# Computing the gMLP gate slices first in the mixer-input projection of a diffusion-trunk step

## Chip, cores and metric

The kernel runs as one program on all 8 cores of one Trainium2 chip, each core with its own share of the tokens and with no exchange between them. The metric is device time in microseconds of the slowest core.

## What is computed

One layer of a hybrid diffusion trunk: a SwiGLU half step, a mixer, a second SwiGLU half step, each with a modulated RMSNorm ahead, and a last RMSNorm. The change lies in the mixer's input, which the reference writes as:

```python
h = rms_norm(x, g) * (1 + scale) + shift
p = h @ w_in                                   # 2048 -> 5 x 1024
q, k, v, u, vg = split(p)
u = gelu(u)
vg = rms_norm(gelu(vg).reshape(.., 8, 128), norm_g)     # norm over each group of 128
s = einsum('gij,bnjgc->bnigc', w_s, vg_chunks) + b_s    # chunks of 128 positions
gated = u * s
```

q, k and v go to attention; `gated` and the attention's output go through w_out. Context keys and values are outputs too (`sk`, `sv`).

## The kernel before, in words

A core works through two groups of tokens, one after the other, with the same code (`run_group`, L521): PH has 512 context tokens of its own and 256 halo tokens that only need k and v; S has 1024 latent tokens. Each group goes through stages that are set apart by barriers of all engines: load and transpose, FFN 1, mixer input (L617 to L721), spatial gating (L726 to L753), attention, mixer output, FFN 2, store. Instructions are added in program order to one stream for each engine (`Sched.add`, L88), and each engine takes its stream in order; waits come from regions read and written. Every kind of instruction is added by a helper, so the trace shows the helper's line: matmuls L255, ScalarE activations L267, VectorE tensor_tensor L270, tensor_scalar L276, reciprocal L289, DMAs L292; only the gate norm's reduce has its own, L713.

**Mixer input.** The 5120 columns of w_in are cut into 20 slabs of 256 columns (1 MB in bf16): slabs 0 to 3 are q, 4 to 7 k, 8 to 11 v, 12 to 15 u, 16 to 19 the v gate (vg). There are four slab buffers `ws`. `wload` (L635) issues a slab's load on the POOL queue: four at the start, and then slab si + 4 after the matmuls of slab si (L695), whose buffer it takes.

The loop over the first 16 slabs (L643) makes q, k and u with the features as rows: for every tile of up to 512 tokens and each half of the slab, 16 matmuls of 512 columns into one of PSUM banks 0 to 3 (`fmb`). v (and in PH k once more, for the output) has the tokens as rows: 16 matmuls of 256 columns for each block of 128 tokens, into banks 4 to 7 (`tmb`). q, k and v are copied out by ScalarE and VectorE in turn; in PH a second copy goes into `ost` (two buffers) and out by a DMA on the SP queue. u goes through `gelu` (L514), five instructions that hand over between the two engines: Square (ScalarE), tensor_scalar and multiply (VectorE), Sigmoid (ScalarE), multiply (VectorE). The last multiply is what frees the bank.

After these 16 slabs come the v-gate slabs 16 to 19 in a loop of their own (L698): for each block `ts` of 128 tokens (4 in PH, 8 in S) two halves of 512 columns, each with 32 matmuls of 256 columns into one bank of 4 to 7 and a gelu, and then one norm over 1024 columns (L712 to L721): Square, reduce over the 8 groups, Sqrt, reciprocal, and two multiplies into `vn`. Sigmoid and Sqrt need different activation tables on ScalarE, and a load of the table (ACT_TABLE_LOAD) stands ahead of each switch.

Then a barrier, and the spatial gating: matmuls of 128 columns that read `vn`, and two VectorE instructions for each bank.

Of the kernel before, what the change touches and what calls it, by code (L numbers as in the profile page):

```python
# [8 lines left out]
AF = mybir.ActivationFunctionType  # L9
ALU = mybir.AluOpType  # L10
# [177 lines left out]
class Builder:  # L188
# [332 lines left out]
    def run_group(self, name, gbase):  # L521
        S = self.S
# [11 lines left out]
        nsub_all, nsub_own = n_all // 128, n_own // 128  # L534
# [3 lines left out]
        hT = self.a_bf(16 * n_all).rearrange("p (c t) -> p c t", c=16)  # L538
# [32 lines left out]
        for ts in range(nsub_all):  # L571
            sb = ts % 2
            tix = ts // 4
            self.dma("sp", stage[sb], xrows(ts), "xst%d" % sb, writes=[("stage", sb)])
            for q in range(4):
                pb = 4 * sb + q
                for r in range(4):
                    dc = 4 * q + r
# [43 lines left out]
        vn = self.a_bf(nsub_own * 1024).rearrange("p (s c) -> p s c", s=nsub_own)  # L622
        gbase2 = self.ptr
        ws = [self.a_bf(4096).rearrange("p (c f) -> p c f", c=16) for _ in range(4)]
        gt1 = [self.a_f32(512) for _ in range(2)]
        gt2 = [self.a_f32(512) for _ in range(2)]
        gv = [self.a_f32(1024) for _ in range(2)]
        gsq = self.a_f32(1024)
        gss = self.a_f32(8)
        gstd = self.a_f32(8)  # L630
        grs = self.a_f32(8)
        ost = [self.a_f32(256) for _ in range(2)]
        Wv = self.w_in.rearrange("(c p) f -> p c f", p=128)

        def wload(si):  # L635
            self.dma("pool", ws[si % 4], Wv[:, :, si * 256:(si + 1) * 256], "ws%d" % (si % 4), writes=[("ws", si % 4)])

        for si in range(4):
            wload(si)
        fmb = [0]  # L640
        tmb = [0]
        gk = [0]
        for si in range(16):  # L643
            typ, w = si // 4, si % 4
            sl = ws[si % 4]
            rs = [("ws", si % 4)]
            if typ in (0, 1, 3):
                ttiles = tiles_all if typ == 1 else tiles_own
                for (c0, n, tix) in ttiles:
                    for cc in range(2):  # L650
                        pb = fmb[0] % 4
                        fmb[0] += 1
                        for dc in range(16):
                            self.mm(self.bank(pb, n), sl[:, dc, cc * 128:(cc + 1) * 128], hT[:, dc, c0:c0 + n],
                                    dc == 0, dc == 15, rs + [("hT", tix, dc)], [("ps", pb)])
                        ch = 2 * w + cc
                        if typ == 0:
                            self.cp(self.evac_engine(), qT[:, ch, c0:c0 + n], self.bank(pb, n), [("ps", pb)], [("qT", ch, tix)])
                        elif typ == 1:
                            if (not isS) and tix == 1:  # L660
                                dstk, wr = self.kT_halo[:, ch, 0:n], [("kTh", ch)]
                            else:
                                dstk, wr = kT[:, ch, c0:c0 + n], [("kT", ch, tix)]
                            self.cp(self.evac_engine(), dstk, self.bank(pb, n), [("ps", pb)], wr)
                        else:
                            k = gk[0] % 2
                            gk[0] += 1
                            self.gelu(self.bank(pb, n), guT[:, ch, c0:c0 + n], n, [("ps", pb)], [("guT", ch, tix)],
                                      gt1[k][:, 0:n], gt2[k][:, 0:n], k)
            if typ in (1, 2):  # L670
                if typ == 1 and isS:
                    subs = []
                elif typ == 1:
                    subs = list(range(4))
                else:
                    subs = list(range(nsub_all))
                for ts in subs:
                    pb = 4 + tmb[0] % 4
                    tmb[0] += 1
                    tix = ts // 4  # L680
                    for dc in range(16):
                        self.mm(self.bank(pb, 256), hT[:, dc, ts * 128:(ts + 1) * 128], sl[:, dc, :],
                                dc == 0, dc == 15, rs + [("hT", tix, dc)], [("ps", pb)])
                    if typ == 2:
                        if (not isS) and ts >= 4:
                            dstv, wr = self.v_halo[:, ts - 4, w * 256:(w + 1) * 256], [("vh", ts - 4, w)]
                        else:
                            dstv, wr = v[:, ts, w * 256:(w + 1) * 256], [("v", ts, w)]
                        self.cp(self.evac_engine(), dstv, self.bank(pb, 256), [("ps", pb)], wr)
                    if (not isS) and ts < 4:  # L690
                        ob = tmb[0] % 2
                        self.cp(self.evac_engine(), ost[ob], self.bank(pb, 256), [("ps", pb)], [("ost", ob)])
                        dst = (self.sk if typ == 1 else self.sv)[ts * 128:(ts + 1) * 128, w * 256:(w + 1) * 256]
                        self.dma("sp", dst, ost[ob], "ost%d" % ob, reads=[("ost", ob)])
            if si + 4 < 20:  # L695
                wload(si + 4)
        gnv = self.gnorm_t
        for ts in range(nsub_own):  # L698
            tix = ts // 4
            k = ts % 2  # L700
            for half in range(2):
                pb = 4 + tmb[0] % 4
                tmb[0] += 1
                for hh in range(2):
                    si = 16 + 2 * half + hh
                    for dc in range(16):
                        self.mm(self.bank(pb)[:, hh * 256:(hh + 1) * 256], hT[:, dc, ts * 128:(ts + 1) * 128],
                                ws[si % 4][:, dc, :], dc == 0, dc == 15,
                                [("ws", si % 4), ("hT", tix, dc)], [("ps", pb)])
                self.gelu(self.bank(pb), gv[k][:, half * 512:(half + 1) * 512], 512, [("ps", pb)], [("gv", k, half)],  # L710
                          gt1[half][:, 0:512], gt2[half][:, 0:512], half)
            self.act(gsq, gv[k], AF.Square, [("gv", k)], [("gsq",)])  # L712
            S.add("dve", lambda h, o=gss, i=gsq: h.tensor_reduce(o, i.rearrange("p (g c) -> p g c", g=8),  # L713
                                                                  mybir.AxisListType.X, ALU.add),
                  reads=[("gsq",)], writes=[("gss",)])
            self.act(gstd, gss, AF.Sqrt, [("gss",)], [("gstd",)], scale=1.0 / 128, bias=self.eps_t)
            self.recip(grs, gstd, [("gstd",)], [("grs",)])
            g3 = gv[k].rearrange("p (g c) -> p g c", g=8)
            self.tt(g3, g3, grs.unsqueeze(2).broadcast_to([128, 8, 128]), ALU.mult,
                    [("gv", k), ("grs",)], [("gv", k)])  # L720
            self.tt(vn[:, ts, :], gv[k], gnv, ALU.mult, [("gv", k), ("gnorm",)], [("vn", ts)])  # L721
        if self.debug and self.debug.get("stop") == name + ":mixin":
            which = self.debug.get("which", "qT")
            return self.dump({"qT": qT, "kT": kT, "v": v, "guT": guT, "vn": vn}[which])
# [12 lines left out]
        for ts in range(nsub_own):  # L737
            tix = ts // 4
            for half in range(2):
                pb = gi % 4  # L740
                k = gi % 2
                gi += 1
                for q in range(4):
                    g = half * 4 + q
# [33 lines left out]
        for half in range(2):  # L778
            self.normmod(mix[:, 8 * half:8 * half + 8, :], mix[:, 8 * half:8 * half + 8, :], tiles_own, 8, 1024,
                         lambda c, tix, half=half: self.gmix_t[:, 8 * half + c:8 * half + c + 1], None,  # L780
                         "mix%d" % half, "mix%d" % half, nt, [6, 7])
        ob = 0
        for i in range(8):
            for (c0, n, tix) in tiles_own:
                for cc in range(2):
                    pb = ob % 4
# [28 lines left out]
        for ts in range(nsub_own):  # L815
            sb = ts % 2
            tix = ts // 4
            for q in range(4):
                pb = 4 * sb + q
                for r in range(4):  # L820
                    dc = 4 * q + r
# [311 lines left out]
```

How the kernel before makes its waits and increments, by code:

```python
                def run(engname, handle):  # L152
                    for (fn, waits, veng, pos) in self.streams[engname]:
                        for (dv, dp) in waits:
                            if dv.startswith("dma:"):
                                handle.wait_ge(sems[dv], 16 * dp)
                            else:
                                handle.wait_ge(sems[dv], cum[dv][dp])
                        if fn is None:
                            continue
                        inst = fn(handle)
                        if veng.startswith("dma:"):
                            inst.then_inc(sems[veng], 16)
                        elif (veng, pos) in self.flag:
                            inst.then_inc(sems[veng], 1)
```

## Time and profile before

| | us |
|---|---|
| median of the runs shown (2) | 5498.04 |
| the two runs | 5426.04 and 5570.04 |
| profiled execution, its own time | 5437.0 |
| its span, slowest core (core 4) | 5435.5 |
| spans of the other cores | 5395.8 to 5424.1 |
| TensorE matmul busy, share of the span | 4491.4, 83% |
| VectorE busy | 2398.2, 44% |
| ScalarE busy | 982.5, 18% |

All times in the rows below are microseconds from the start of the span of the profiled execution's core 4, unless marked ns. PE is TensorE, DVE VectorE, ACT ScalarE, POOL GpSimd, SP SyncE. A busy share is an average over stages that have different limits; the mixer-input stage is some 240 us of the span in PH and some 345 us in S. In the chain of waits, "issue" is time in which an engine waited for nothing that the profile shows.

### The profile page before, as it was taken

The page shows a single profiled execution, that of the slowest core. Times are in us where ns is not written, and L with a number is a line of the kernel's source. Part 1 is how long each engine was busy: PE and PEld are TensorE (multiplying, and loading weights), DVE is VectorE, ACT ScalarE, POOL GpSimd, SP SyncE. Part 2 cuts the span into 40 slices and gives each one's busy share as a digit, 9 for nine tenths or more (in the row PEclk, how much of TensorE's full clock was granted, in tenths as well). Part 3 has the DMA queues.
Part 4 walks back from the last instruction along what each step waited for, and adds up shares of the span by engine and source line. Part 5 has one row for each costly group of instructions (what it writes and reads, how often), then busy time and mean ns, then how long its engine had stood idle before and what let it go on. Part 6 is the DMA issues. An engine that isn't in the chain of part 4 may idle for free.

```text
span 5435.5 us, 62193 instructions; the slowest of 8 cores (5395.8 to 5435.5 us)
## 1 busy us (share of the span) xinstructions
PE 4491.4 (83%) x22796; PEld 1997.4 (37%) x23120; DVE 2398.2 (44%) x3855; ACT 982.5 (18%) x1515; POOL 415.6 (8%) x403
## 2 busy tenths in 40 slices
PE   2198999969568999589999997894776899999996
PEld 2144444426323333233333332363222333333332
DVE  0144444541424544455554455135444354445555
ACT  0110000021331000320000002123885300000003
POOL 1111111100001111000000000100000000000000
PEclk6599999989769999799999998996998899999998
DMA  9999999939359999275555552651115445555531
GB/s 160 123 130 143 144 133 138 135 40 129 48 62 116 133 131 128 98 93 69 64 69 70 70 70 70 86 70 31 45 40 109 62 63 70 70 70 70 70 55 62
DMA packets 665365, 481.06 MB, mean 89 GB/s; under 512 B 8192, under 2 KB 635136, under 8 KB 661488
## 3 DMA queue, kind: packets, MB, share of 16 engines
q0 software_dynamic: 652400, 412.90, 61.7%
q1 hardware_dynamic: 12672, 64.17, 3.4%
q8 instruction: 195, 3.19, 0.2%
q14 instruction: 98, 0.80, 0.1%
HBM read 864.74 MB, written 25.17 MB: 164 GB/s over the span
## 4 chain that ended last, share of the span: by engine, by line
PE 71%; DMA 12%; ACT 6%; issue 6%; DVE 5%; POOL 0%; DVEq 0%; ACTq 0%; SPq 0%; POOLq 0%
PE ps L255 70%; DMA arena<-w_ada 6%; ACT arena L267 6%; DVE arena L270 3%; DMA arena<-w2u 2%; DMA arena<-w_in 1%; PE ps L259 1%; DMA arena<-xs 1%; DVE arena L279 1%; DMA arena<-xp 1%; DMA arena<-w1u 0%; DVE arena L289 0%; ACT L267 0%; DMA ys<-arena 0%; DVE arena L713 0%
## 5 line engine op out<-in xcount | busy, mean ns | idle before, releaser
L255 PE MATMUL ps<-arena 128*128 128x512 bf16 (+3 forms) x22348 | 4417.8, 341 | 798.5 <-DVE arena L270 180.0
L255 PEld LDWEIGHTS ps<-arena 128*128 128x128 bf16 (+1 forms) x22672 | 1928.6, 99 | 3287.2 <-issue 1824.8
L279 DVE SCALAR_TENSOR_TENSOR arena<-ps,arena 128x512 f32<-128x512 f32 (+1 forms) x2512 | 1577.6, 706 | 124.6 <-PE ps L255 124.5
L270 DVE TENSOR_TENSOR arena<-arena,ps 128x512 bf16<-128x512 f32 (+2 forms) x404 | 266.2, 659 | 1793.8 <-PE ps L255 1727.7
L267 ACT ACTIVATE arena<-ps 128x512 bf16<-128x512 f32 (+5 forms) x836 | 450.9, 558 | 3319.1 <-PE ps L255 3310.8
L267 ACT ACTIVATE arena<-arena 128x512 bf16<-128x512 f32 (+10 forms) x493 | 414.0, 871 | 569.1 <-PE ps L255 207.8
L270 DVE TENSOR_TENSOR arena<-arena 128x512 bf16<-128x512 bf16 (+6 forms) x544 | 314.7, 589 | 200.6 <-ACT arena L267 187.5
L289 DVE RECIPROCAL arena<-arena 128x512 f32<-128x512 f32 (+2 forms) x32 | 66.3, 2072 | 335.5 <-ACT arena L267 335.5
L259 PE MATMUL ps<-arena 128*128 128x128 f32 x448 | 73.5, 339 | 137.3 <-ACT arena L267 49.7
L286 DVE CAST arena<-ps 128x512 bf16<-128x512 f32 (+1 forms) x52 | 29.5, 568 | 254.0 <-PE ps L255 241.8
L292 POOL DMA_DIRECT2D arena<-w1d x44 | 30.8, 699 | 1211.2 <-PE ps L255 1211.2
L259 PEld LDWEIGHTS ps<-arena 128*128 128x128 f32 x448 | 68.8, 181 | 142.2 <-issue 142.2
L286 DVE COPY arena<-ps 128x512 f32<-128x512 f32 (+1 forms) x76 | 45.4, 606 | 165.0 <-PE ps L259 90.0
L292 POOL DMA_DIRECT2D arena<-w2d x44 | 30.9, 702 | 1055.8 <-PE ps L255 1055.8
L292 POOL DMA_DIRECT2D arena<-w_ada x72 | 82.9, 1154 | 220.6 <-PE ps L255 218.2
L270 DVE TENSOR_TENSOR arena<-ps,arena 64x256 bf16<-64x256 f32 (+4 forms) x92 | 52.8, 574 | 103.1 <-ACT arena L267 101.0
L292 POOL DMA_DIRECT2D arena<-w_in x40 | 45.9, 1150 | 614.6 <-PE ps L255 376.6
L292 POOL DMA_DIRECT2D arena<-w1g x44 | 51.0, 1159 | 496.2 <-PE ps L255 343.4
L284 ACT CAST arena<-ps 128x256 bf16<-128x256 f32 (+1 forms) x68 | 31.3, 460 | 315.1 <-PE ps L255 271.1
L292 POOL DMA_DIRECT2D arena<-w2g x44 | 51.6, 1173 | 356.2 <-PE ps L255 274.5
L292 POOL DMA_DIRECT2D arena<-w_out x16 | 18.3, 1151 | 648.1 <-DVE arena L270 493.8
L267 ACT ACT_TABLE_LOAD x38 | 48.8, 1283 | 94.8 <-DVE arena L270 39.7
(22 smaller groups left out, 216.0 us busy)
## 6 DMA issues: line engine op xcount, KB each, us to landing
arena<-w_ada POOLq DMA_DIRECT2D x72, 1024.0 KB, 25.2
arena<-w1g POOLq DMA_DIRECT2D x44, 1024.0 KB, 22.3
arena<-w1u POOLq DMA_DIRECT2D x44, 1024.0 KB, 25.2
arena<-w1d POOLq DMA_DIRECT2D x44, 1024.0 KB, 9.9
arena<-w2g POOLq DMA_DIRECT2D x44, 1024.0 KB, 16.4
arena<-w2u POOLq DMA_DIRECT2D x44, 1024.0 KB, 20.8
arena<-w2d POOLq DMA_DIRECT2D x44, 1024.0 KB, 10.3
arena<-w_in POOLq DMA_DIRECT2D x40, 1024.0 KB, 10.7
```

Of the source, the lines that this page charges most:

```text
L255: self.S.add("pe", lambda h: h.matmul(out, lhsT=lhsT, rhs=rhs, start=start, stop=stop), reads=reads, writes=writes)
L259: self.S.add("pe", lambda h: h.transpose(out, in_, ident), reads=reads, writes=writes)
L267: self.S.add("act", lambda h: h.activation(out, in_, func, **kw), reads=reads, writes=writes)
L270: self.S.add(eng, lambda h: h.tensor_tensor(out, in0, in1, op), reads=reads, writes=writes)
L279: self.S.add("dve", lambda h: h.scalar_tensor_tensor(out, in0, scalar, in1, op0, op1), reads=reads, writes=writes)
L284: self.S.add("act", lambda h: h.copy(out, in_), reads=reads, writes=writes)
L286: self.S.add(eng, lambda h: h.tensor_copy(out, in_), reads=reads, writes=writes)
L289: self.S.add("dve", lambda h: h.reciprocal(out, in_), reads=reads, writes=writes)
L292: self.S.add(q, lambda h: h.dma_start(out=out, in_=in_), reads=reads, writes=writes, dma_key=key)
```

## The change

The slabs are taken in another order: 16 to 19 (vg) first, then 12 to 15 (u), then 0 to 11 (q, k, v). `pos` is a slab's place in that order, and picks its buffer. The v-gate loop runs over halves outside and token blocks inside, so one pass uses two slabs for all blocks; gelu and norm are done for each half of 512 columns (4 groups) by themselves. A pass is followed by the loads of the two slabs at `4 + 2 * pr` and `5 + 2 * pr`. Then the loop over the other 16 slabs runs as before. The gate's banks (4 to 7) and u's (0 to 3) stay.

```diff
-        def wload(si):
-            self.dma("pool", ws[si % 4], Wv[:, :, si * 256:(si + 1) * 256], "ws%d" % (si % 4), writes=[("ws", si % 4)])
-        for si in range(4):
-            wload(si)
+        order = [16, 17, 18, 19, 12, 13, 14, 15] + list(range(12))
+        def wload(pos):
+            si = order[pos]
+            self.dma("pool", ws[pos % 4], Wv[:, :, si * 256:(si + 1) * 256], "ws%d" % (pos % 4), writes=[("ws", pos % 4)])
+        for pos in range(4):
+            wload(pos)
...
-        for si in range(16):
+        for pr in range(2):
+            for ts in range(nsub_own):
+                tix = ts // 4
+                k = gi_ % 2
+                gi_ += 1
+                pb = 4 + tmb[0] % 4
+                tmb[0] += 1
+                for hh in range(2):
+                    pos = 2 * pr + hh
+                    for dc in range(16):
+                        self.mm(self.bank(pb)[:, hh * 256:(hh + 1) * 256], hT[:, dc, ts * 128:(ts + 1) * 128],
+                                ws[pos % 4][:, dc, :], dc == 0, dc == 15,
+                                [("ws", pos % 4), ("hT", tix, dc)], [("ps", pb)])
+                gvh = gv[k][:, 0:512]
+                self.gelu(self.bank(pb), gvh, 512, [("ps", pb)], [("gv", k)], gt1[k][:, 0:512], gt2[k][:, 0:512], k)
+                self.act(gsq[:, 0:512], gvh, AF.Square, [("gv", k)], [("gsq",)])
+                S.add("dve", lambda h, o=gss[:, 0:4], i=gsq[:, 0:512]: h.tensor_reduce(
+                    o, i.rearrange("p (g c) -> p g c", g=4), mybir.AxisListType.X, ALU.add),
+                    reads=[("gsq",)], writes=[("gss",)])
+                self.act(gstd[:, 0:4], gss[:, 0:4], AF.Sqrt, [("gss",)], [("gstd",)], scale=1.0 / 128, bias=self.eps_t)
+                self.recip(grs[:, 0:4], gstd[:, 0:4], [("gstd",)], [("grs",)])
+                g3 = gvh.rearrange("p (g c) -> p g c", g=4)
+                self.tt(g3, g3, grs[:, 0:4].unsqueeze(2).broadcast_to([128, 4, 128]), ALU.mult,
+                        [("gv", k), ("grs",)], [("gv", k)])
+                self.tt(vn[:, ts, pr * 512:(pr + 1) * 512], gvh, gnv[:, pr * 512:(pr + 1) * 512], ALU.mult,
+                        [("gv", k), ("gnorm",)], [("vn", ts, pr)])
+            wload(4 + 2 * pr)
+            wload(5 + 2 * pr)
+        for pos in range(4, 20):
+            si = order[pos]
...
-            if si + 4 < 20:
-                wload(si + 4)
...
+            if pos + 4 < 20:
+                wload(pos + 4)
```

The lines left out of the `-` side are the old v-gate loop, L697 to L721 of the code above.

## Rows read from the trace of the kernel before

**Rows 1.** The page: its chain by engine, and its group of table loads.

```profile
PE 71%; DMA 12%; ACT 6%; issue 6%; DVE 5%; POOL 0%; DVEq 0%; ACTq 0%; SPq 0%; POOLq 0%
...
L267 ACT ACT_TABLE_LOAD x38 | 48.8, 1283 | 94.8 <-DVE arena L270 39.7
```

**Rows 2.** Windows of S: busy us of each engine (instructions), PEclk, DMA share, GB/s.

```profile
3417.00:3421.00 4.00, 3.75 (x9) 1.31 (x10) 0.00 (x0) 0.00 (x0) 0.00 (x0) 0.50 1.24 146
...
3652.00:3761.00 109.00, 62.42 (x463) 50.17 (x461) 56.75 (x77) 46.92 (x61) 0.00 (x0) 0.75 0.00 1
```

**Rows 3.** The chain of waits in S: start us, us, what.

```profile
3641.46 0.69 issue
3642.15 9.23 DMA arena<-w_in
...
3665.23 0.43 DVE arena L276
...
3667.82 0.64 ACT arena L267
3668.55 0.44 DVE arena L270
...
3671.19 0.70 DVE arena L270
3671.97 1.07 ACT arena L267
3673.13 1.23 DVE arena L713
...
3676.44 1.24 DVE arena L270
...
3678.91 0.43 DVE arena L276
...
3761.17 0.60 PE ps L255 x4
```

**Rows 4.** Timeline of S, end of u: start us, us, engine, operation [idle before <-releaser].

```profile
3628.13 1.14 POOL L292 DMA_DIRECT2D arena<-w_in  x1 [12.67 <-PE ps L255]
3628.39 1.11 DVE L276 TENSOR_SCALAR arena<-arena 128x512 f32<-128x512 f32 x1 [0.72 <-ACT arena L267]
...
3638.05 0.60 ACT L267 ACTIVATE arena<-ps 128x512 f32<-128x512 f32 x1 [0.81 <-PE ps L255]
...
3641.50 0.60 ACT L267 ACTIVATE arena<-ps 128x512 f32<-128x512 f32 x1 [0.81 <-PE ps L255]
```

**Rows 5.** The chain of waits in PH.

```profile
1392.49 0.69 issue
...
1459.99 0.60 PE ps L255 x4
```

**Rows 6.** Groups of the v-gate part of S: xcount | busy us, mean ns | idle before <-releasers.

```profile
L270 DVE TENSOR_TENSOR arena<-arena,ps 128x512 f32<-128x512 f32 x30 | 20.6, 687 | 22.9 <-ACT arena L267 21.3
...
L270 DVE TENSOR_TENSOR arena<-arena 128x1024 f32<-128x1024 f32 (+1 forms) x16 | 19.6, 1226 | 1.7
L267 ACT ACT_TABLE_LOAD x15 | 19.2, 1283 | 37.0 <-DVE arena L270 25.8 <-DVE arena L713 11.2
L713 DVE TENSOR_REDUCE arena<-arena 128x8 f32<-128x1024 f32 x8 | 9.8, 1220 | 10.0 <-ACT arena L267 10.0
```

**Rows 7.** Timeline: first matmuls of the mixer-input stage in PH and in S.

```profile
1222.10 123.13 PE L255 MATMUL ps<-arena 128*128 128x512 bf16 x843 [38.76 <-DMA arena<-w_in]
...
3417.25 8.11 PE L255 MATMUL ps<-arena 128*128 128x512 bf16 x25 [45.38 <-DMA arena<-w_in]
```

**Rows 8.** Tile w_in, first (min) and second (max) slab of PH, then of S.

```profile
DMA to landing us min/median/max: 11.7/14.7/17.7
...
DMA to landing us min/median/max: 12.1/14.9/17.7
```

**Rows 9.** Tile sv.

```profile
DMA to landing us min/median/max: 1.8/4.7/7.1
```

More of the change, by code:

```diff
@@ L642, in run_group @@
         gk = [0]
-        for si in range(16):
+        gnv = self.gnorm_t
+        gi_ = 0
+        for pr in range(2):
[28 more added lines that the diff above has]
+            si = order[pos]
             typ, w = si // 4, si % 4
-            sl = ws[si % 4]
-            rs = [("ws", si % 4)]
+            sl = ws[pos % 4]
+            rs = [("ws", pos % 4)]
             if typ in (0, 1, 3):
@@ L694, in run_group @@
                         self.dma("sp", dst, ost[ob], "ost%d" % ob, reads=[("ost", ob)])
-            if si + 4 < 20:
-                wload(si + 4)
[L697 to L721, printed above, removed]
+            if pos + 4 < 20:
+                wload(pos + 4)
         if self.debug and self.debug.get("stop") == name + ":mixin":
```

## Prediction

> **What bounds the kernel now.** I read the page's chain first: most of the span is TensorE work, so anything that keeps TensorE waiting is paid in full [rows 1]. The windows by stage come next, because an average hides what the change touches. TensorE opens the mixer-input stage at granted clock 0.50, the lower of its two levels (1.2 of 2.4 GHz); in the v-gate part of group S it is busy for only 62.4 of 109 us, at clock 0.75 [rows 2]. So TensorE does not bound the v-gate part. The chain of waits says what it is: after the last u slice TensorE waits 9.2 us for the slab that was issued only then, and from there a serial exchange between ScalarE and VectorE repeats every 13.68 us (from 3665.23 to 3678.91), one turn for each block of 128 tokens, until the spatial gating starts at 3761.17 [rows 3]. TensorE needs 6.9 us of a turn (64 matmuls of 256 columns, at half the 0.216 us that the u slices' matmuls of 512 take, from 3.45 us for 16 [rows 4]). From the end of u to the start of spatial gating that part takes 3761.17 - 3641.46 = 119.7 us in S, and 1459.99 - 1392.49 = 67.5 us in PH [rows 3, 5].
>
> **What one turn costs after the change.** A turn now holds two gelus of 512 columns and one norm of 1024. Afterwards it holds one gelu and one norm of 512, and there are twice as many. The fixed parts of the norm (two table loads, Sqrt, reciprocal, hand-overs) are paid twice. I take the new turn from the old by subtraction:
> - one gelu leaves: from the first gelu's last multiply to the second's, 3671.19 - 3668.55 = 2.64 us [rows 3];
> - the Square of 1024 columns (1.07) becomes one of 512; the Sigmoid of 512 took 0.64 [rows 3]: -0.43;
> - a VectorE multiply of 1024 takes 1226 ns, one of 512 takes 687: -0.54 for each of the two multiplies, and the same for the reduce (1220 ns at 1024) [rows 6]: -1.62.
>
> 13.68 - 2.64 - 0.43 - 1.62 = 8.99, so 9.0 us a turn. Nothing overlaps from turn to turn: ScalarE and VectorE take their instructions in order, and the next gelu's first VectorE instruction stands behind this norm's last multiply. The table load does not hide either, since its idle time before ends with a VectorE release in 37.0 us of 15 loads [rows 6]. TensorE's 3.45 us (6.9 at half clock) fits into 9.0. The reduce and Square of 512 are not in the trace. Bounds: a 512-column VectorE instruction took as little as 0.43 [rows 3], which gives 8.7; charging both as at 1024 gives 9.0 + 0.54 + 0.43 = 9.95. I stay at 9.0, as every other pair of sizes scales like this.
>
> **The sum for S** (16 turns), from the first matmul, 3417.25 [rows 7]:
> - The first turn needs two slabs. The second slab was issued 1.15 us after the first and landed 17.7 us after its issue, against 12.1 [rows 8]: 6.8 us later. Before, the first slab alone gave 13.8 us of q work (four units of 3.45), which hid that. Then 16 matmuls at clock 0.50 (0.216 each, so 3.5 us), then the first Square (0.60 and 0.1 hand-over) [rows 4]: 11.0.
> - 16 turns of 8.99: 143.8.
> - The first u gelu stands behind them on both engines and frees its bank after table load, Sigmoid and multiply: 2.59 + 0.73 (3665.23 to 3668.55) and 0.69 [rows 3, 6]: 4.0.
> - TensorE meanwhile runs ahead, but u has four banks (0 to 3): four units, 13.8 us, are done under cover, and then it waits. q to u took 3641.46 - 3417.25 = 224.2, with the cold start once; it starts cold again after this wait, so 224.2 - 13.8 = 210.4 remain. The u gelus drain in 2.64 a unit against TensorE's 3.45 (ScalarE waited 0.81 us for TensorE at each unit [rows 4]), so they hold nothing up.
> - The last v copy and the barrier, an estimate: one piece of VectorE as long as a multiply of 512 (0.69) [rows 6] and a hand-over: 0.9.
>
> 11.0 + 143.8 + 4.0 + 210.4 + 0.9 = 370.1, against 3761.17 - 3417.25 = 343.9 now: **+26.2 us**.
>
> **The sum for PH** (8 turns), from 1222.10 [rows 7]: second slab 7.1 us after the first [rows 8], with matmuls and Square 11.3; 8 x 8.99 = 71.9; 4.0; q to u took 1392.49 - 1222.10 = 170.4, less 13.8 is 156.6; 0.9. Together 244.7 against 1459.99 - 1222.10 = 237.9 now [rows 5, 7]: **+6.8 us**.
>
> What is bought stands in these sums too: the waits for the last slab go, as each v-gate slab now has a turn of others before it, and 13.8 us of u run under each chain. That is less than the 9.0 x 2 - 13.68 = 4.3 us that each of the 12 token blocks pays more (51.8 in all).
>
> **What I cost at nothing.** SyncE's stores of v come last before the PH barrier now; they took 1.8 to 7.1 us to land beside the slab loads [rows 9]. In the new order no slab is left to load after the first v slice, and two TensorE units follow the last store, so I add 0; without that cover it is 5. The POOL queue issues the same 20 loads in a group; four of them now fall into the v-gate turns. A VectorE TENSOR_SCALAR beside such an issue took 1.11 instead of 0.43 [rows 4]: at worst 8 x 0.7 = 5.5 us in all, taken as 0 because it must meet that one instruction. Slabs for u and q in PH are consumed every 6.9 us; four are loaded before TensorE resumes, so they stay ahead.
>
> **Total.** +33 us on the profiled execution (5437.0, of which the span is 5435.5): 5470. That execution lies 61 us below 5498.04, the median of two runs which are 144 us apart, and 11 above the lower of them.
>
> **A rule of the Trainium skill weighed.** From the reduce's start to the first multiply 3.31 us pass, and they hold the reduce (1.22) and one load of 1283 ns [rows 3, 6]; 0.8 us is left for Sqrt, reciprocal and hand-overs. The Trainium skill, ScalarE: Activation LUTs, What ACT_TABLE_LOAD costs, puts a switch at the same 1283 ns and a drain of some 1380 ns on top. The row has no room for that drain on this path. By that rule the 24 further switches would cost 33 us more, as an estimate from its figure.
>
> **Rivals.**
> - *The halves cost half* (other side): the fixed parts overlap with the neighbouring turn, for instance by ScalarE loading the Sqrt table while VectorE still reduces. Then a turn is 13.68 / 2 = 6.84, and 24 turns save 51.6 us of my sum: 5437 + 33 - 52 = 5418. It decides from a turn of 9.0 - 33 / 24 = 7.6 us down. For it: ScalarE is busy for only 46.9 of 109 us [rows 2]. Against it: each load stands idle until VectorE releases it. 10 in 100.
> - *Each further switch costs more than its load*: one more load length (1.28 us) for each of the 26 further switches (24, and one into u in each group) is 33 us: 5503. For it: the loads are doubled and nothing covers them; against it: the 3.31 us above. The page of the Trainium skill named above (ScalarE: Activation LUTs) states a surcharge of this kind. 7 in 100.
> - *TensorE hides the chain*: if u, q and k could run on beside it, all idle time of the part would go, 119.7 - 8 x 6.9 = 64 in S and 40 in PH, less 13 for the second slabs: 5437 - 91 = 5346. Against it: u has four banks, and all later copies out of PSUM queue behind the chain on the same two engines. 3 in 100.
> - *The order has a further price*: v stores at the barrier, POOL beside VectorE, a second slab that lands later with eight cores loading: 5 to 20 us more, 5485. 10 in 100.
>
> **How the numbers follow.** The forecast has 70 in 100; its own range is 5463 (turns of 8.7) to 5504 (turns of 9.95, and the 11 us costed at nothing). The full range goes down to 5440, between forecast and the first rival, and leaves that one and the third out. Upwards it takes in the slower rivals, and runs spread like the two shown, whose median lay 61 above: 5470 + 61 = 5531; I say 5540. Within 2% is 109 us either way, about what a measurement of this kernel can tell from no change. No case reaches that; faster takes a chain that vanishes and more, 0.01; slower takes turns of 12.1 us, 0.02; the rest, 0.97, is within 2%.
>
> **What would show it.** In the changed profile: multiplies of 512 every 9.0 us, 16 turns in S and 8 in PH; 64 table loads instead of 38 [rows 1]; a wait of some 7 us for the second slab at the start of the stage and none before its end; TensorE idle for over 20 us after the fourth u unit in S; 370 us from the first matmul of S to spatial gating, and 245 in PH. Turns under 7.6 us, or a first u bank freed well before the last v-gate norm, would make the forecast wrong.

## The result, and the profile after

The changed kernel takes 5464.73 us (median of 11 runs) against 5437.81 us for the kernel before (median of 10); the ratio is 1.006, 95% interval [1.0042, 1.0078]. That is slower by 23 to 42 us, and the same by the 2% that a verdict goes by. The forecast was +33 us, and 5470.

The ratio compares executions in which no die ran at a lower granted clock, eight of the changed kernel (mean 5461.0 us) and six of the one before (5428.5 us), and for the same reason the row of q's rotation below is of cores 0 to 3 (0.92, the others 0.90). The ratios of the experiments rest on two to six executions, against three to nine of the kernel before.

Stage times tell more than the total. The table gives the time from the first matmul of the mixer-input stage to the first matmul of spatial gating, the median over the eight cores of one profiled execution, read from each core's timeline. The runs come from several chips. Each ratio is to executions of the kernel before on the same chip, but the stage times are all set against the one profile of before; on the chip of the two rows without a ratio the kernel before took some 0.5% less (mean 5401.0), an estimated 1 to 2 us of a stage, so differences of that size say nothing.

| kernel | PH | S | sum against before | ratio of total time |
|---|---|---|---|---|
| before | 239.3 | 343.9 | | |
| changed | 243.9 | 370.0 | +30.7 | 1.006 [1.0042, 1.0078] |
| order alone | 236.6 | 345.6 | -1.0 | 1.0019 [0.9986, 1.0052] |
| halves alone | 250.2 | 373.8 | +40.8 | 1.0079 [1.0053, 1.0105] |
| changed, Identity for Sqrt | 223.0 | 328.6 | -31.6 | 0.9943 [0.992, 0.9967] |
| changed, six banks for u | 245.9 | 360.1 | +22.8 | 1.0064 [1.0031, 1.0098] |
| the same, q's rotation shifted | 237.8 | 363.0 | +17.6 | too few runs |
| changed order, norm later | 203.8 | 290.1 | -89.3 | 0.9855 [0.9807, 0.9903] |
| order of before, norm later | 225.9 | 312.7 | -44.6 | 0.9932 [0.9909, 0.9954] |
| norm later, first slab ahead | 204.4 | 291.4 | -87.4 | too few runs |

The changed kernel's profile is of core 2 (span 5464.1 us). First the page's chain and its group of table loads, which answer to [rows 1]:

```profile
PE 70%; DMA 12%; ACT 6%; issue 6%; DVE 5%; POOL 0%; DVEq 0%; ACTq 0%; SPq 0%; POOLq 0%
...
L267 ACT ACT_TABLE_LOAD x64 | 82.1, 1283 | 125.2 <-DVE arena L270 66.0
```

64 loads instead of 38, as counted. Then the timeline of S from the first matmul on (start us, us, engine, operation [idle before <-releaser]), which answers to [rows 3, 7]:

```profile
3418.05 3.57 PE L255 MATMUL ps<-arena 128*128 128x256 bf16 x16 [44.63 <-DMA arena<-w_in]
...
3425.06 22.16 PE L255 MATMUL ps<-arena 128*128 128x256 bf16 x176 [3.43 <-DMA arena<-w_in]
...
3429.43 0.43 DVE L276 TENSOR_SCALAR arena<-arena 128x512 f32<-128x512 f32 x1 [24.60 <-ACT arena L267]
...
3438.40 0.42 DVE L276 TENSOR_SCALAR arena<-arena 128x512 f32<-128x512 f32 x1
...
3447.38 0.42 DVE L276 TENSOR_SCALAR arena<-arena 128x512 f32<-128x512 f32 x1
...
3456.35 0.42 DVE L276 TENSOR_SCALAR arena<-arena 128x512 f32<-128x512 f32 x1
```

The reader sees the second slab at 3425.06, 7.0 us after the first matmul, the first gelu's VectorE instruction at 3429.43, and from there a turn every 8.98 us. The same view 130 us later shows TensorE at the end of its lead:

```profile
3532.30 19.13 PE L255 MATMUL ps<-arena 128*128 128x256 bf16 x94 [3.85 <-DVE arena L270]
...
3577.62 7.63 PE L255 MATMUL ps<-arena 128*128 128x512 bf16 x27 [26.19 <-DVE arena L270]
```

It finishes the last gate unit and four u units by 3551.4, then stands for 26.2 us until VectorE frees u's first bank at 3577.6. The groups of the gate's part in S (the answer to [rows 6]):

```profile
L270 DVE TENSOR_TENSOR arena<-arena,ps 128x512 f32<-128x512 f32 x33 | 22.7, 688 | 35.4 <-ACT arena L267 33.7
L270 DVE TENSOR_TENSOR arena<-arena 128x512 f32<-128x512 f32 (+1 forms) x32 | 22.2, 693 | 3.3
L664 DVE TENSOR_REDUCE arena<-arena 128x4 f32<-128x512 f32 x16 | 11.0, 686 | 13.2 <-ACT arena L267 13.2
```

The reduce of 512 columns takes 686 ns, where the subtraction gave 681.

### The profile page after: what moved, and what is told of

It is laid out like the page before. It is cut to its first block, busy times and chain, and to the rows that moved or that the text cites. A ratio compares the mean times of both kernels' runs of the same rounds, so it can differ in the third digit from the quotient of the medians.

```text
span 5464.1 us, 62391 instructions; the slowest of 8 cores (5412.0 to 5464.1 us)
## 1 busy us (share of the span) xinstructions
PE 4505.8 (82%) x22796; PEld 2003.5 (37%) x23120; DVE 2402.8 (44%) x3903; ACT 1021.0 (19%) x1565; POOL 416.3 (8%) x403
## 4 chain that ended last, share of the span: by engine, by line
PE 70%; DMA 12%; ACT 6%; issue 6%; DVE 5%; POOL 0%; DVEq 0%; ACTq 0%; SPq 0%; POOLq 0%
PE ps L255 69%; DMA arena<-w_ada 6%; ACT arena L267 5%; DMA arena<-w2u 4%; DVE arena L270 3%; PE ps L259 1%; ACT L267 1%; DMA arena<-w_in 1%; DVE arena L279 1%; DMA arena<-xs 1%; DMA arena<-xp 0%; POOL arena L292 0%; DVE arena L289 0%; DVE arena L664 0%; DMA ys<-arena 0%
## 5 line engine op out<-in xcount | busy, mean ns | idle before, releaser
L267 ACT ACTIVATE arena<-arena 128x512 bf16<-128x512 f32 (+7 forms) x517 | 420.1, 842 | 551.5 <-PE ps L255 195.7
L270 DVE TENSOR_TENSOR arena<-arena 128x512 f32<-128x512 f32 (+4 forms) x568 | 318.6, 571 | 209.2 <-ACT arena L267 190.3
L289 DVE RECIPROCAL arena<-arena 128x4 f32<-128x4 f32 (+2 forms) x44 | 68.1, 1549 | 343.3 <-ACT arena L267 343.3
## 6 DMA issues: line engine op xcount, KB each, us to landing
arena<-w_in POOLq DMA_DIRECT2D x40, 1024.0 KB, 13.7
```

The costliest lines, as they stand in the source:

```text
L267: self.S.add("act", lambda h: h.activation(out, in_, func, **kw), reads=reads, writes=writes)
L270: self.S.add(eng, lambda h: h.tensor_tensor(out, in0, in1, op), reads=reads, writes=writes)
L289: self.S.add("dve", lambda h: h.reciprocal(out, in_), reads=reads, writes=writes)
```

## Experiments

**Order alone.** The new order of slabs, with the turn of before (two gelus, one norm of 1024 columns):

```diff
-        for pr in range(2):
-            for ts in range(nsub_own):
+        for ts in range(nsub_own):
+            for half in range(2):
...
-            wload(4 + 2 * pr)
-            wload(5 + 2 * pr)
+        for pos in range(4, 8):
+            wload(pos)
```

> The changed order with the norm over 1024 columns as before (token blocks outside, two gelus and one norm a turn, turn 13.68 us). My theory: the new order by itself costs nothing; the halved turns are what costs. From the first matmul to spatial gating: the second half of turn 0 waits for the fourth slab (20.0 us after the first in S), so 24.2 + 9.75 + 7 x 13.68 to the first u gelu, + 4.0 + 210.4 + 0.9 = 345 us in S (before 343.9) and 238 in PH (before 239, the median of the cores): ratio 1.000 to the kernel before. Rival 'the order costs' (second slab, and u, q, k, v standing behind the gate's work on ScalarE and VectorE): S stays near 370, PH near 244, ratio 1.006.

Measured: 345.6 in S, 236.6 in PH, ratio 1.0019 [0.9986, 1.0052]. The rival's 1.006 lies outside the interval, and its stage times are 24 us off in S and 7 in PH. Moving the gate to the front costs and saves nothing that this can tell. The chain of waits of S shows why it saves nothing (start us, us, what):

```profile
3394.55 27.89 DMA arena<-w_in
...
3425.27 0.44 DVE arena L276
3435.03 0.43 DVE arena L276
...
3449.05 0.43 DVE arena L276
...
3462.73 0.43 DVE arena L276
```

The last wait for a slab, which stood ahead of the chain before [rows 3], has moved to the front: the first norm spans all four gate slabs, so it waits for the fourth load. Turns are 13.7 us as before (3449.05 to 3462.73).

**Halves alone.** The order of before, with gelu and norm for each half of 512 columns, halves inside:

```diff
         for ts in range(nsub_own):
             for half in range(2):
...
+                gvh = gv[k][:, 0:512]
+                self.gelu(self.bank(pb), gvh, 512, ...)
+                self.act(gsq[:, 0:512], gvh, AF.Square, ...)
...
-            self.act(gsq, gv[k], AF.Square, ...)
```

> The order of before with a norm for each half of 512 columns. My theory: turns of 8.98 us, 16 in S and 8 in PH; the first one hides in the wait for the last slab, the other 15 take 134.6 us where 105.5 stood (S: +29, to 373 us from the first matmul to spatial gating) and the other 7 take 62.8 where 50.8 stood (PH: +12, to 251). Sum +41 us, ratio 1.0076 to the kernel before, so slower than the change itself. Rival 'the order costs': ratio 1.000.

Measured: 373.8 in S, 250.2 in PH, 1.0079 [1.0053, 1.0105], all within 1 us or 0.0003 of my theory; the rival's 1.000 is out. The chain of waits of S:

```profile
3640.24 9.24 DMA arena<-w_in
...
3653.71 0.44 DVE arena L276
...
3662.70 0.43 DVE arena L276
...
3788.90 0.60 PE ps L255 x4
```

So halving the turn costs 41 us and the order alone nothing; the two together cost 31. No run takes the 10 us between apart. My reading is that a pass over halves needs two slabs to start and not four (the second was there 7.0 us after the first matmul in the changed kernel, the fourth 19.5 us after it in the run before, 3403.10 to 3422.57), and that two of u's slabs can load while the second pass still runs.

**No switch of tables.** Which part of a turn is paid twice? The changed kernel with the square root left out:

```diff
-                self.act(gstd[:, 0:4], gss[:, 0:4], AF.Sqrt, [("gss",)], ...
+                self.act(gstd[:, 0:4], gss[:, 0:4], AF.Identity, [("gss",)], ...
```

> The changed kernel with Identity in the place of Sqrt on ScalarE (same size, scale and bias): the square root is left out, and with it the reason to switch tables. My theory: both loads of a turn (1.28 us each) stand on the chain and nothing else does that belongs to the switch, so a turn falls from 8.98 to 6.45 us; S 370 - 40 = 330, PH 244 - 20 = 224; ratio to the kernel before about 0.994. Rival A, the loads are hidden and the many small pieces cost: turn stays at 9, ratio 1.006. Rival B, a switch costs a drain of 1.38 us beside its load, as the Trainium skill (ScalarE: Activation LUTs, What ACT_TABLE_LOAD costs) has it: turn near 3.7 us, below the 4.1 us of VectorE's own work, so at most down to that; ratio 0.987 or lower.

Measured: 328.6 in S, 223.0 in PH, 0.9943 [0.992, 0.9967]. The timeline of S on its slowest core, 0:

```profile
3417.95 0.42 DVE L276 TENSOR_SCALAR arena<-arena 128x512 f32<-128x512 f32 x1
3418.48 0.69 DVE L270 TENSOR_TENSOR arena<-arena,ps 128x512 f32<-128x512 f32 x1
3419.26 0.63 ACT L267 ACTIVATE arena<-arena 128x512 f32<-128x512 f32 x1 [2.61 <-DVE arena L270]
...
3424.37 0.42 DVE L276 TENSOR_SCALAR arena<-arena 128x512 f32<-128x512 f32 x1
```

The Sigmoid starts 0.09 us after the multiply's end, with no load between, and a turn is 6.42 us. The fall from 8.98 is 2.56, twice 1.283: both loads stood on the chain in full, and nothing else went with them. Rival A is out. So is rival B: no time beyond the loads left the chain, and ScalarE was idle ahead of them, waiting for VectorE. The Trainium skill (ScalarE: Activation LUTs, What ACT_TABLE_LOAD costs) adds a drain of some 1380 ns to a switch, which this chain does not show. The loads are 2.56 of the 4.3 us that a block pays more for its two turns; the other 1.7 (Sqrt, reciprocal, hand-overs) have no run of their own.

**Six banks for u.** How far TensorE runs ahead:

```diff
-                pb = 4 + tmb[0] % 4
+                pb = 4 + tmb[0] % 2
...
-                        pb = fmb[0] % 4
+                        pb = (0, 1, 2, 3, 6, 7)[fmb[0] % 6] if typ == 3 else fmb[0] % 4
```

> The changed kernel with two PSUM banks for the gate (4, 5) and six for u (0 to 3, 6, 7). My theory: TensorE's lead under the chain is a number of u banks, 3.45 us each, so two more banks take 6.9 us off each group: S 363, PH 237 from the first matmul to spatial gating, 1 to 3 us less if TensorE no longer starts cold; ratio to the kernel before 1.0035. Rival: the lead is set by something else (loads of u's slabs, the order on ScalarE and VectorE), no gain, ratio 1.006; or two banks are too few for the gate and turns grow over 9.0 us, ratio over 1.006.

Measured: S 360.1, so 9.9 less than the changed kernel; PH 245.9, so 2.0 more, where I expected 6.9 less. The total, 1.0064 [1.0031, 1.0098], can't tell 1.0035 from 1.006. In S, from the moment u's first bank comes free to spatial gating, the changed kernel takes 210.6 us and this one 201.9 (medians of the cores). The 8.7 us are two units of 3.45 and 1.8 for the cold start: TensorE begins this stretch at a granted clock of 0.58 after its wait of 26.2 us, and at 1.00 here, where it waited 1.25 us. The windows of S show it (busy us of each engine, granted clock, DMA share, GB/s; core 2 of the changed kernel, then core 7 of this run):

```profile
3577.60:3581.60 4.00, 3.98 (x11) 1.45 (x12) 2.50 (x5) 1.49 (x3) 0.00 (x0) 0.58 0.00 0
```

```profile
3579.00:3583.00 4.00, 3.94 (x19) 1.85 (x20) 2.65 (x5) 1.33 (x3) 0.00 (x0) 1.00 0.14 20
```

The remaining 1 us lies ahead of that moment and is not explained. The timeline of TensorE in PH (core 7) shows the miss:

```profile
1280.85 27.06 PE L255 MATMUL ps<-arena 128*128 128x256 bf16 x128 [3.93 <-DVE arena L270]
1308.84 7.07 PE L255 MATMUL ps<-arena 128*128 128x512 bf16 x32 [0.93 <-DVE arena L270]
1324.70 5.55 PE L255 MATMUL ps<-arena 128*128 128x512 bf16 x19 [8.80 <-DVE arena L270]
```

Six u units run under the chain and the wait ahead of the seventh is 0.9 us instead of 26.1. But PH has only eight u units; q's first unit then takes bank 0, where the seventh u unit waits for its gelu behind six others, and TensorE stands for 8.8 us while the third and fourth of q's four banks are free.

**The same, with q starting in a free bank.**

```diff
-                        pb = (0, 1, 2, 3, 6, 7)[fmb[0] % 6] if typ == 3 else fmb[0] % 4
+                        pb = (0, 1, 2, 3, 6, 7)[fmb[0] % 6] if typ == 3 else (fmb[0] + 2) % 4
```

> The changed kernel with two banks for the gate and six for u as in the run before, and q's rotation shifted by two, so that q's first unit in PH takes a bank that no u unit waits in. My theory: in the run before, S gained 10 us from the two more banks while PH lost 2, since PH has only 8 u units and q's first bank was that of the seventh, which is freed last; with a free bank PH comes to 237 to 239 us from the first matmul to spatial gating (246 changed, 246 in the run before), S stays at 360. Rival: PH is held by the late loads of u's slabs, then it stays at 246.

Measured: PH 237.8 (expected 237 to 239), S 363.0 (360). TensorE's timeline in PH, core 0:

```profile
1266.32 13.97 PE L255 MATMUL ps<-arena 128*128 128x512 bf16 x62 [0.99 <-DVE arena L270]
1282.17 48.01 PE L255 MATMUL ps<-arena 128*128 128x512 bf16 x279 [1.88 <-DVE arena L270]
```

The 8.8 us wait ahead of q's first unit is gone; 1.9 us are left ahead of its third, which takes the seventh u unit's bank. PH was held by a bank, not by its slabs. In S the same shift costs. TensorE's timeline of S in the run before (core 7) and in this one (core 0):

```profile
3579.06 61.24 PE L255 MATMUL ps<-arena 128*128 128x512 bf16 x283 [1.25 <-DVE arena L270]
```

```profile
3508.86 34.69 PE L255 MATMUL ps<-arena 128*128 128x512 bf16 x156 [1.23 <-DVE arena L270]
3545.95 74.41 PE L255 MATMUL ps<-arena 128*128 128x512 bf16 x338 [2.40 <-DVE arena L270]
```

The run before goes from u into q without a wait; here TensorE stands for 2.4 us ahead of q's first unit, on all eight cores. S has sixteen u units, so q now starts in the bank of the fifteenth, where it started in that of the thirteenth. That is most of the 3 us that S lost; one profile stands behind it.

**Norm later, changed order.** If the turn is what costs, it can be cut without leaving anything out: one Sqrt and one reciprocal for all turns and the multiplies by it (`vnorm`) after u, and the reduce (`pend`) behind the next turn's first two VectorE instructions:

```diff
                 self.tt(t2, t1, P, ALU.mult, ...)
+                if pend:
+                    pend.pop()()
...
-                self.act(gstd[:, 0:4], gss[:, 0:4], AF.Sqrt, ...)
-                self.recip(grs[:, 0:4], gstd[:, 0:4], ...)
-                self.tt(g3, g3, grs[:, 0:4].unsqueeze(2).broadcast_to([128, 4, 128]), ALU.mult, ...)
...
+            if pos == 7:
+                vnorm()
```

> The changed order with the norm taken out of the turns: a turn keeps gelu, the multiply by the gain, Square and reduce (the reduce issued behind the next turn's first two VectorE instructions); one Sqrt and one reciprocal for all turns and the multiplies by them follow after the u slabs, beside q's matmuls. Nothing is left out; vn is rounded to bf16 once more. My theory: without table loads and hand-overs a turn falls to VectorE's own work, 3.3 us, under TensorE's 3.45, so the stage is TensorE's: second slab and first turn 10.3, 15 units of 3.45, 221 for the other slabs, 1.7 cold, 0.9: 286 us in S from the first matmul to spatial gating (344 before, 370 changed), 207 in PH (239, 244); ratio to the kernel before 0.984. Rival: the wait of u behind the gate's work on ScalarE and VectorE costs whatever the turn is, so the gain stays at the table loads alone, as in the run with Identity (0.994).

Measured: 290.1 in S, 203.8 in PH, 0.9855 [0.9807, 0.9903]; faster than both kernels, by 53 to 105 us against the one before. The rival's 0.994 is out: the wait of u behind the gate's work is not a fixed price, it shrinks with the turns. The groups of the gate's part in S on core 7:

```profile
L276 DVE TENSOR_SCALAR arena<-arena 128x512 f32<-128x512 f32 x13 | 6.3, 481 | 31.1 <-ACT arena L267 31.1
...
L267 ACT ACT_TABLE_LOAD x1 | 1.3, 1283 | 1.4 <-DVE arena L270 1.4
```

One load stands ahead of these 13 turns, where the changed kernel has two in each. S is 4 us over my figure, and the timeline shows why:

```profile
3394.64 0.43 DVE L276 TENSOR_SCALAR arena<-arena 128x512 f32<-128x512 f32 x1 [0.52 <-ACT arena L267]
...
3398.69 0.43 DVE L276 TENSOR_SCALAR arena<-arena 128x512 f32<-128x512 f32 x1 [0.52 <-ACT arena L267]
```

A turn is 4.05 us, not 3.3, since VectorE waits 0.52 us in every turn for ScalarE, which takes the norm's Square before the next gelu's. So the gate's part is still not TensorE's (3.45). That PH came out 3 us under my figure (203.8 for 207) was not looked into.

**Norm later, order of before.** The same edit with the v gate last, and the late norm at the very end:

```diff
         for ts in range(nsub_own):
             for half in range(2):
...
+                if pend:
+                    pend.pop()()
...
+        pend.pop()()
...
+        vnorm()
```

> The same late norm in the order of before (v gate last; Sqrt, reciprocal and the 16 or 8 multiplies at the very end). My theory: the order pays once the turn is short, since the wait for the last slab (10 to 12 us a group) and the end (last gelu, table load, Sqrt, multiplies, some 17 us in S, 12 in PH) stay in the open: 305 us in S, 220 in PH, ratio to the kernel before 0.989, so 0.005 above the same in the changed order. Rival: the order is worth nothing with short turns either, both ratios equal.

Measured: 312.7 in S, 225.9 in PH, 0.9932 [0.9909, 0.9954]: slower than in the changed order by 22.6 us in S and 22.1 in PH. So with short turns the order pays, more than I had worked out (19 and 13), and the intervals of the two runs don't overlap. My figures for this run were missed by 8 us in S and 6 in PH, and its expected ratio, 0.989, lies outside the interval. The chain of waits at the end of S shows what lies open there, and a turn of 4.04 us:

```profile
3627.15 0.44 DVE arena L276
...
3631.19 0.44 DVE arena L276
...
3684.41 1.28 ACT L267
3685.71 0.35 ACT arena L267
...
3686.16 0.56 DVE arena L289
...
3686.81 9.73 DVE arena L270 x16
...
3696.68 0.60 PE ps L255 x4
```

12 us pass from the load of Sqrt's table to spatial gating; when the gate comes first, they lie beside q. My figures took TensorE's 3.45 us for a turn; 0.6 us more in each of the 15 and 7 turns behind the first makes 9 and 4 us, as an estimate, most of the miss.

**Norm later, first slab ahead.** Can the wait for the second slab be filled? In the first pass, the first slab's matmuls for four token blocks come ahead of any of the second:

```diff
-                for hh in range(2):
+                for hh, t2s in (((0, range(4)), (1, (0,))) if (pr, ts) == (0, 0) else ((1, (ts,)),) if pr == 0 and ts < 4
+                                else ((0, (ts,)), (1, (ts,)))):
```

> The run with the late norm, with one more edit: in the first pass the matmuls of the first slab are issued for four token blocks (four banks) before any of the second slab. My theory: TensorE stands still for 6.8 us between the first and the second slab's landing only because its program order asks for the second slab; with four blocks' worth of first-slab work (64 matmuls of 256 columns, 6.9 us at full clock) that wait is filled, 5 to 6 us a group: S 284 from the first matmul to spatial gating (290), PH 198 (204); ratio to the kernel before 0.984. Rival: the later stages are set by the slabs' landing, not by TensorE, so nothing moves.

Measured: 291.4 in S, 204.4 in PH; nothing moved, and my theory falls. The totals alone would not have shown it: 5312 us against 5401 (means of two and of five executions on its chip) is 0.984, as expected, and can't be told from the 0.9855 of the run without this edit. TensorE's timeline of S (core 3) shows that the wait was filled:

```profile
3353.50 20.29 PE L255 MATMUL ps<-arena 128*128 128x256 bf16 x160 [46.30 <-DMA arena<-w_in]
...
3374.06 3.65 PE L255 MATMUL ps<-arena 128*128 128x256 bf16 x32 [0.27 <-DVE arena L270]
...
3378.11 3.65 PE L255 MATMUL ps<-arena 128*128 128x256 bf16 x32 [0.40 <-DVE arena L270]
```

But then TensorE waits for VectorE, 0.4 us in every unit. The first turn can't start before the second slab either way, and turns of 4.05 us set the pace from there; work done ahead of the slower engine gained nothing here.

## Why the prediction was right, and where it was not

The mechanism and the sum of the stages held. The step that failed is the last one, from the difference to a number to be compared; it stands under **The base**.

- **The turn.** Forecast 8.99 us by subtraction, bounds 8.7 and 9.95; measured 8.98. The run without the square root shows 2.56 us of it to be the two loads, and the run of halves alone shows that it is the whole cost: +41 us where 12 blocks at 4.3 us, less the first turn of each group under the slab's wait, were expected to give 41.
- **The sums.** S: 370.1 forecast, 370.0 measured. PH: 244.7 forecast, 245.8 on core 2 and 243.9 as median. The terms hold one by one on core 2: in S 11.4 to the first turn (11.0 forecast), 143.6 for the turns (143.8), 4.6 to u's first free bank (4.0), 210.4 for the rest (211.3); in PH 10.8 (11.3), 73.0 (71.9), 4.3 (4.0) and 157.8 (157.5). TensorE's idle time after the fourth u unit: over 20 us forecast, 26.2 measured. Its lead is u's banks, as the run with six banks shows in S, and the one with q's rotation shifted in PH.
- **The second slab.** 6.8 us forecast, 7.0 measured. The run with the first slab ahead shows that this term is a wait of the whole chain for that slab, not of TensorE's program order.
- **A row misread, at no cost.** The 9.2 us for the last slab in [rows 3] are its load's time in the chain. TensorE still had matmuls on the three slabs before it and stood idle for 4.87 us, as the timeline of the kernel before shows. No term of the sums uses the 9.2.

```profile
3651.51 17.14 PE L255 MATMUL ps<-arena 128*128 128x256 bf16 x144 [4.87 <-DMA arena<-w_in]
```

- **v's stores, added as 0.** This term was mis-sized, by little. The tile's row, the chain and TensorE's timeline of the changed kernel's PH (core 2):

```profile
DMA to landing us min/median/max: 1.7/1.7/8.2
```

```profile
1416.50 8.25 DMA sv<-arena
```

```profile
1425.52 13.59 PE L255 MATMUL ps<-arena 128*128 128x256 bf16 x123 [1.44 <-DVE arena L286]
...
1458.47 1.05 PE L255 MATMUL ps<-arena 128*128 128x128 bf16 x16 [1.35 <-DVE arena L286]
```

  The stores got as quick as expected (median 1.7 against 4.7 in [rows 9]) except for the first two, which ran beside the last slab load and took 8.25 and 7.38 us; VectorE waited 6.7 us for the first one's buffer, and TensorE 1.4 us for VectorE. On core 4 TensorE's wait was 0.7 us, and on the other six cores there was none. The 1.35 us ahead of spatial gating stand on every core; they are the last v copy and the barrier, forecast at 0.9. The barrier did not wait for a store.
- **POOL beside VectorE, added as 0.** In PH on core 2 one TENSOR_SCALAR of a turn, during an issue on POOL, took 0.97 us instead of 0.43. That turn and two more were longer, at 9.25 to 9.53 us, 1.2 us together. In the two others one instruction began late (a multiply at 1250.69, a Square at 1264.65), neither during an issue on POOL; what held them is open.
- **The base.** The step that failed is the one from difference to number. The difference was sound: +33 us forecast, +30.7 by the stages, and 5461.0 - 5428.5 = 32.5 by the means of the executions compared. But the prediction added it to the profiled execution alone (5437.0) and left the 5470 beside a median of 5498.04, from two runs 144 us apart. Against that median the same number reads as a gain of 28 us, the opposite of what the sum says. The prediction saw the 61 us between the two and used them for the top of its range (5531), but did not say that this median was no base for the comparison. The later runs showed that it was none: over ten runs the median is 5437.81, 60 us lower. That 5470 comes so near 5464.73 is in part luck: the profiled execution lay 8.5 us above the mean of the six, and the number lies 9 us above that of the eight.

The rivals: halves at half the cost, a dearer switch, and TensorE hiding the chain are all excluded by the turn of 8.98 us and by TensorE's wait of 26.2 us. The further price of the order was there in small part: on core 2 1.4 us for the stores and 1.2 us in three turns of PH.

## What to carry to other kernels

Before a loop is cut into smaller turns, split one turn of the trace into the part that scales with the size and the part that doesn't: here two table loads of 1.28 us and the hand-overs were paid 24 times instead of 12, and that outweighed everything the new order hid. A reordering is worth what the reordered work lets run beside it, so shorten the serial chain first and reorder then: the same order of slabs was worth nothing with turns of 13.7 us and some 45 us with turns of 4, of which 12 in S are the late norm that then lies beside q. And work a difference out on the execution that the rows come from, and say plainly which number it is to be added to.

## What the runs showed that was not expected

- A bank can hold TensorE up while other banks are free: with eight u units in six banks, q's first unit stood 8.8 us for the bank of the seventh; starting two banks further on took 6.9 of it away in PH, and cost 2.4 in S with its sixteen units.
- A 128 KB store beside a 1 MB slab load took 8.25 us (6.3 to 8.25 over the eight cores), and 1.7 us in the median, with no slab load left.
- After the late norm, the order of two Squares on ScalarE (the norm's ahead of the next gelu's) set VectorE's pace, 0.52 us in each turn of 4.05. Exchanging them was not tried.
